# SiLU rows of the LayerNorm between the last gate blocks, and the side taps' sum copied into PSUM by ScalarE

### What does this kernel compute?

```python
def layernorm(x, g, b):
    xf = x.astype(jnp.float32)
    mu = jnp.mean(xf, axis=-1, keepdims=True)
    var = jnp.mean(jnp.square(xf - mu), axis=-1, keepdims=True)
    y = (xf - mu) * lax.rsqrt(var + EPS) * g.astype(jnp.float32) + b.astype(jnp.float32)
    return y.astype(x.dtype)

def mixer_a(u, w_in, conv_w, conv_b, ln_g, ln_b, w_out):
    a, b, z = jnp.split(u @ w_in, 3, axis=-1)
    glu = a * jax.nn.sigmoid(b)
    y = lax.conv_general_dilated(
        glu, conv_w[:, None, :], window_strides=(1,),
        padding=[(CONV_WIDTH - 1, 0)],
        dimension_numbers=('NWC', 'WIO', 'NWC'),
        feature_group_count=CONV_CH)
    y = jax.nn.silu(layernorm(y + conv_b, ln_g, ln_b))
    return (y * jax.nn.silu(z)) @ w_out
...
# reference(): layer 0
    u = rmsnorm(x, norm_g[i])
    h = x + mixer_a(u, w_in_a[j], conv_w[j], conv_b[j], ln_g[j], ln_b[j], w_out_a[j])
    ple_gate = jax.nn.sigmoid(rmsnorm(h, ple_norm_g[i]) @ w_ple_gate[i])
    h = h + ple_gate * (p[i] @ w_ple_proj[i])
    k_sh, v_sh = jnp.split(rmsnorm(h, kv_norm_g) @ w_kv, 2, axis=-1)
# layer 1: queries and a gate from one projection, three dilated causal
# attention groups over k_sh and v_sh, output projection, gated embedding add
```

### What does the change do?

One gate block more (11 instead of 10) is computed behind the channels, and 4 instead of 3 behind the statistics. ScalarE copies a channel's `part` into CONV (`seed`) once GpSimd's last add and the convolution of the channel before are done; all main taps of VectorE then accumulate in PSUM, where the first one used to read `part`. After the statistics ScalarE runs `ln_silu` of the first blocks ahead of the SiLU of the trailing gate blocks, which are spread between further rows (TRAIL_AT); gates run BEFORE_HI = 5 blocks ahead of high and low parts, so that the high part of a block is written in a later step, just ahead of the SiLU of a block eight further on; VectorE's order changes likewise. The load of a gate row moves from `ln_hi` to a place right behind the gate that frees its buffer.

```diff
--- before.py
+++ after.py
@@ -71,8 +71,9 @@
 
 WARM = 18
 LEAD = 3
-TRAIL = 10
-STATS_AT = 3
+TRAIL = 11
+STATS_AT = 4
+BEFORE_HI = 5
 FIRST = 2
 STAT_BEFORE = 2
 AHEAD = 3
@@ -131,8 +132,10 @@
 
 HI_WITH_KEY = {m: [n for n in ACT_HI if B_KQ <= n <= AT_KQ["q", 1, 3] and with_key(n) == m] for m in range(PAIRS)}
 
-TRAIL_LOW = {2 * AHEAD - 1 + i * AHEAD: n for i, n in enumerate(Z_LAST[TRAIL - STATS_AT:])}
-LEAD_AT = {AHEAD + (KT * (j + 1) - 1) // LEAD + 2: B_OUTA + PARTS + j for j in range(2 * LEAD - PARTS)}
+Z_AFTER = Z_LAST[TRAIL - STATS_AT:]
+TRAIL_AT = dict(zip((2, BEFORE_HI, BEFORE_HI + 2), Z_AFTER[1:]))
+TRAIL_LOW = {2 * AHEAD - 1 + i * AHEAD: n for i, n in enumerate(Z_AFTER)}
+LEAD_AT = {(KT * (j + 1) - 1) // LEAD + 3: B_OUTA + PARTS + j for j in range(2 * LEAD - PARTS)}
 
 
 
@@ -308,7 +311,7 @@
 
 
         GB, GA, GZ = bank(0, 2), bank(2, 2), bank(4, 2)
-        Z_BANKS = (4, 0)
+        LAST_Z = 4
 
         RAW_B, RAW_A = bank(4, 2), bank(6, 2)
         CONV = psum[:, 6 * BANK:6 * BANK + RUN]
@@ -344,6 +347,7 @@
         n_log, n_root, n_tmp, n_hi, n_lo = (sem(s) for s in ("n_log", "n_root", "n_tmp", "n_hi", "n_lo"))
         sig_ready, glu_ready, glu_pad, glu_halo, conv_step, y_ready = (
             sem(s) for s in ("sig_ready", "glu_ready", "glu_pad", "glu_halo", "conv_step", "y_ready"))
+        conv_seed = sem("conv_seed")
         z_ready, z_stored = sem("z_ready"), sem("z_stored")
         sums_zero, part_first, prod_ready, part_add, sq_ready, sum_add, sq_add = (
             sem(s) for s in ("sums_zero", "part_first", "prod_ready", "part_add", "sq_ready", "sum_add", "sq_add"))
@@ -383,6 +387,9 @@
         eps_row = SIG[:, 0:NK]
         gained = (raw_g, TMP)
 
+        def z_bank(i):
+            return (GZ, GB)[(TRAIL - 1 - i) % 2]
+
         def vec(col):
             return vecs[:, col:col + 1]
 
@@ -650,14 +657,14 @@
                     add_stat(ones_c[:, :], halves(sum_sq[:, :]), E2, True, True, ln_stat)
                 z = ORDER0[n][1]
                 pe.wait_ge(z_ready, z if i == 0 else z - 1)
-                z_gemm(n, (GZ, GB)[i % 2])
+                z_gemm(n, z_bank(i))
 
 
             pe.wait_ge(z_ready, CT - 1)
             for k in range(CT):
                 pe.wait_ge(yz_lo, k + 1)
                 for m in range(LEAD):
-                    if k == 0 and ACC[m] == Z_BANKS[(TRAIL - 1) % 2]:
+                    if k == 0 and ACC[m] == LAST_Z:
                         pe.wait_ge(z_ready, CT)
                     tile = k * LEAD + m
                     n = B_OUTA + tile // KT
@@ -982,8 +989,7 @@
             def first_product(c):
                 halo(c)
                 if c >= 2:
-
-                    act.wait_ge(conv_step, (c - 2) * (MAIN - 1) + 1)
+                    act.wait_ge(conv_seed, c - 1)
                 act.wait_ge(glu_halo, 2 * (c + 1))
                 act.activation(part[:, c % 2, :], tap(c % 2, 0), ACT.Identity, scale=vec(V_CW + c * TAPS),
                                bias=vec(V_CB + c)).then_inc(part_first, 1)
@@ -995,6 +1001,13 @@
                         act.wait_ge(part_add, g - 1)
                     act.activation(prod[:, g % 2, :], tap(c % 2, k), ACT.Copy,
                                    scale=vec(V_CW + c * TAPS + k)).then_inc(prod_ready, 1)
+
+            def seed(c):
+
+                act.wait_ge(part_add, (c + 1) * (SIDE - 1))
+                if c:
+                    act.wait_ge(y_ready, 2 * c)
+                act.activation(CONV, part[:, c % 2, :], ACT.Copy).then_inc(conv_seed, 1)
 
             def channel_square(c):
                 act.wait_ge(y_ready, 2 * (c + 1))
@@ -1043,6 +1056,7 @@
                 weights_hi(n + PARTS)
                 if c:
                     side_products(c - 1, *STAGES[2])
+                    seed(c - 1)
                 weights_hi(n + 1 + PARTS)
                 first_product(c)
                 side_products(c, *STAGES[0])
@@ -1055,10 +1069,11 @@
             for i, n in enumerate(Z_LAST[:TRAIL - STATS_AT]):
                 if i == TRAIL - STATS_AT - 1:
                     channel_square(CT - 1)
-                z_out(n, (GZ, GB)[i % 2])
+                z_out(n, z_bank(i))
                 if i < 2:
                     side_products(CT - 1, *STAGES[1 + i])
                 if i == 2:
+                    seed(CT - 1)
                     channel_square(CT - 2)
 
 
@@ -1094,22 +1109,28 @@
                 else:
                     act.wait_ge(gemm_done, B_OUTA)
                 act.activation(UK[:, c, :], Y[:, c, :], ACT.Copy).then_inc(yz_hi, 1)
+
+            def z_trail(n):
+                z_out(n, z_bank(Z_LAST.index(n)))
+
+
+            ln_silu(0)
+            ln_silu(1)
+            z_trail(Z_AFTER[0])
+            ln_silu(2)
+            for c in range(CT + BEFORE_HI):
+                if c in TRAIL_AT:
+                    z_trail(TRAIL_AT[c])
                 if c + 2 < CT:
+                    act.wait_ge(yz_ready, c + 1)
                     z_load(c + 2)
-
-            for i in range(TRAIL - STATS_AT, TRAIL - 1):
-                z_out(Z_LAST[i], (GZ, GB)[i % 2])
-            for c in range(AHEAD):
-                ln_silu(c)
-
-            for c in range(CT):
-                ln_hi(c)
+                done = c - BEFORE_HI
+                if done >= 0:
+                    ln_hi(done)
                 if c + AHEAD < CT:
                     ln_silu(c + AHEAD)
-                if c == 1:
-                    z_out(Z_LAST[-1], (GZ, GB)[(TRAIL - 1) % 2])
-                if c + AHEAD in LEAD_AT:
-                    weights_hi(LEAD_AT[c + AHEAD])
+                if done in LEAD_AT:
+                    weights_hi(LEAD_AT[done])
             act.dma_start(cos[:, :], cs_in[0]).then_inc(rope_in, 16)
             act.dma_start(sin[:, :], cs_in[1]).then_inc(rope_in, 16)
 
@@ -1405,21 +1426,19 @@
 
             def convolve(c):
                 dve.wait_ge(glu_ready, 2 * (c + 1))
-                dve.wait_ge(part_add, (c + 1) * (SIDE - 1))
-                if c:
-                    dve.wait_ge(y_ready, 2 * c)
+                dve.wait_ge(conv_seed, c + 1)
                 dve.wait_ge(glu_halo, 2 * (c + 1))
                 done = c * (MAIN - 1)
                 for t in range(MAIN):
                     j = SIDE + t
-                    src, acc = tap(c % 2, j), CONV if t else part[:, c % 2, :]
+                    src = tap(c % 2, j)
                     if t:
                         dve.wait_ge(conv_step, done + t)
                     if t < MAIN - 1:
-                        dve.scalar_tensor_tensor(out=CONV, in0=src, scalar=vec(V_CW + c * TAPS + j), in1=acc,
+                        dve.scalar_tensor_tensor(out=CONV, in0=src, scalar=vec(V_CW + c * TAPS + j), in1=CONV,
                                                  op0=ALU.mult, op1=ALU.add).then_inc(conv_step, 1)
                     else:
-                        for dst, s, a in zip((Y[:, c, 0:OWN], Y[:, c, NK - 1:OWN - 1:-1]), own_other(src), own_other(acc)):
+                        for dst, s, a in zip((Y[:, c, 0:OWN], Y[:, c, NK - 1:OWN - 1:-1]), own_other(src), own_other(CONV)):
                             dve.scalar_tensor_tensor(out=dst, in0=s, scalar=vec(V_CW + c * TAPS + j), in1=a,
                                                      op0=ALU.mult, op1=ALU.add).then_inc(y_ready, 1)
 
@@ -1451,14 +1470,13 @@
 
             for c in range(AHEAD):
                 ln_norm(c)
-            ln_gate(0)
-            ln_gate(1)
-            for c in range(CT):
+            for c in range(CT + BEFORE_HI):
+                if c < CT:
+                    ln_gate(c)
                 if c + AHEAD < CT:
                     ln_norm(c + AHEAD)
-                ln_low(c)
-                if c + 2 < CT:
-                    ln_gate(c + 2)
+                if c >= BEFORE_HI:
+                    ln_low(c - BEFORE_HI)
 
             def add_square(m, buf, squared, signal):
```

### What does the profiler show before the change?

The page is one execution under the profiler, slowest core; times in us unless marked ns, Lnnn a source line. Parts: engine busy times, 40 slices in busy tenths (PEclk is TensorE's granted clock), DMA queues, the critical chain, the costliest instruction groups (busy, mean ns, idle before and its releaser), DMA issues.

```text
span 1070.2 us, 12737 instructions; the slowest of 8 cores (1064.4 to 1070.2 us)
## 1 busy us (share of the span) xinstructions
PE 1007.3 (94%) x4918; PEld 851.1 (80%) x4918; DVE 760.5 (71%) x884; ACT 454.6 (42%) x601; POOL 640.6 (60%) x356
## 2 busy tenths in 40 slices
PE   6889999999999999998798999899999997899997
PEld 5668888887887878997788999899779995556553
DVE  3987999999999999995696012867210778778731
ACT  5554545446464545533452002422213454565422
POOL 1359697878797897976985454545333354555300
PEclk6999999999999999998899999999999998899999
DMA  8301112111121111156644212121221133333550
GB/s 252 98 21 60 54 59 73 53 45 57 57 73 40 54 59 61 67 162 193 184 136 129 77 60 79 41 78 60 62 75 43 58 118 99 118 116 121 182 191 21
DMA packets 27996, 95.90 MB, mean 90 GB/s; under 512 B 3360, under 2 KB 3872, under 8 KB 27808
## 3 DMA queue, kind: packets, MB, share of 16 engines
q1 hardware_dynamic: 22032, 77.33, 23.5%
q10 hardware_dynamic: 5904, 17.76, 5.2%
HBM read 88.79 MB, written 6.29 MB: 89 GB/s over the span
## 4 chain that ended last, share of the span: by engine, by line
PE 47%; DVE 30%; POOL 9%; issue 8%; ACT 3%; DMA 2%; DVEq 0%; SPq 0%; ACTq 0%; POOLq 0%
PE psum L573 31%; DVE psum L1419 15%; PE psum L718 6%; POOL part L489 5%; PE psum L831 3%; PE psum L754 2%; POOL W_lo L456 2%; DVE Y L1446 2%; PE psum L592 2%; DVE prob L1570 2%; DMA W_raw<-in_w 2%; PE psum L813 1%; DVE XN L1327 1%; PE psum L791 1%; POOL GLU L497 1%
## 5 line engine op out<-in xcount | busy, mean ns | idle before, releaser
L456 POOL TENSOR_TENSOR W_lo<-W_raw,W_hi 128x1024 fp32r<-128x1024 f32 x121 | 307.9, 2551 | 164.6 <-ACT W_hi L907 162.0
L573 PE MATMUL psum<-U,W_hi 128*128 128x512 f32 (+1 forms) x1536 | 385.5, 373 | 18.4 <-DVE U L1332 5.8
L1419 DVE SCALAR_TENSOR_TENSOR psum<-glu,vecs,psum 128x720 f32<-128x720 f32 x336 | 326.9, 973 | 11.9
L573 PEld LDWEIGHTS psum<-U,W_hi 128*128 128x128 f32 x1536 | 280.8, 191 | 65.9 <-DVE U L1332 8.1
L489 POOL TENSOR_TENSOR part<-part,prod 128x720 f32<-128x720 f32 x112 | 199.5, 1781 | 65.0 <-ACT prod L996 55.7
L573 PE MATMUL psum<-U,W_lo 128*128 128x512 f32 (+1 forms) x768 | 222.4, 371 | 0.0
L573 PEld LDWEIGHTS psum<-U,W_lo 128*128 128x128 f32 x768 | 143.2, 191 | 21.0
L996 ACT ACTIVATE prod<-glu,vecs 128x720 f32<-128x720 f32 x112 | 96.9, 890 | 86.7 <-POOL part L489 86.7
L573 PE MATMUL psum<-UK,W_hi 128*128 128x352 f32 x512 | 116.6, 330 | 15.1 <-ACT TMP L1012 6.1
L573 PEld LDWEIGHTS psum<-UK,W_hi 128*128 128x128 f32 x512 | 88.5, 192 | 18.6 <-DVE YR L1450 6.4
L907 ACT ACTIVATE W_hi<-W_raw 128x1024 fp32r<-128x1024 f32 x91 | 94.1, 1051 | 9.5 <-DMA W_raw<-in_w 7.5
(11 more groups left out here) (189 smaller groups left out, 1473.7 us busy)
## 6 DMA issues: line engine op xcount, KB each, us to landing
W_raw<-in_w SPq DMA_DIRECT2D x122, 512.0 KB, 3.7
W<-in_w SPq DMA_DIRECT2D x18, 512.0 KB, 6.2
z_dram<-TMP ACTq DMA_DIRECT2D x16, 352.0 KB, 2.3
cos<-z_dram ACTq DMA_DIRECT2D x8, 352.0 KB, 3.6
sin<-z_dram ACTq DMA_DIRECT2D x8, 352.0 KB, 3.8
H<-in_xkT ACTq DMA_DIRECT2D x1, 2816.0 KB, 13.1
XF<-in_xT ACTq DMA_DIRECT2D x4, 512.0 KB, 11.1
XF<-in_xT SPq DMA_DIRECT2D x4, 512.0 KB, 17.3
```

The lines of the kernel that those rows point to most:

```text
L456: pool.tensor_tensor(W_lo[:, n % PARTS, :], W_raw[:, n % RAWS, :], W_hi[:, n % PARTS, :].bitcast(F32), ALU.subtract).then_inc(w_split, 1)
L573: last = pe.matmul(acc[:, to:to + n_cols], w[:, n % PARTS, cols], xs, start=start and j == 0, stop=stop and j == 2)
L1419: dve.scalar_tensor_tensor(out=CONV, in0=src, scalar=vec(V_CW + c * TAPS + j), in1=acc, op0=ALU.mult, op1=ALU.add).then_inc(conv_step, 1)
```

### How long did it take before?

| | |
|---|---|
| time, median of 3 runs (lowest to highest) | 1087.45 us (1072.38 to 1184.24) |
| profiled execution: time, span of its slowest core | 1071.98 us, 1070.2 us |
| spans of the 8 cores in it | 1064.4 to 1070.2 us |
| busy over the span: PE, DVE, ACT, POOL | 94%, 71%, 42%, 60% |
| 250 to 350 us: busy PE, DVE | 97.84 and 96.15 of 100 us |
| statistics products on PE (L592) | 492.57 to 497.60 us |
| the two gate blocks (96 products) that follow | 16.07 us from 497.61 |
| end of the first three output blocks (chain) | 583.05 us |
| mean granted TensorE clock, 480:490, 490:500, 500:520, 520:540 | 1.00, 0.66, 1.00, 0.83 |

### Did it help?

Run time went down by 0.66%.

The ratio of the kernel after to the kernel before is 0.9934, 95% interval [0.9908, 0.9960]: about 7 us less of 1072. The forecast was 10 us less. Over 20 executions of each kernel the lowest time was 1065.63 us (before 1071.45) and the median 1068.86 us (before 1077.02); the ratio is taken without the executions that are some per cent longer on one die. The profiled execution has a span of 1065.0 us (before 1070.2).

What follows compares the result with a forecast made beforehand. VectorE's convolution was to bound until about 490 us, then the norm-to-low-part chain. Statistics at 494.5 plus 31 plus 45 is 571 against 583; with 2 us of leftover waits, 10 us gained: 1062 against 1072 us, range 1054 to 1075.

Steps and rivals of the forecast that it cites:

- What the copy saves: Convolution, first main step of each channel: 0.97 us from PSUM instead of 1.41 us, 16 x 0.44 = 7.0 us less.
- What the copy exposes: Convolution: copy exposed 0.6 to 1 us in five channels with a gate block, about 4 us, plus about 1 us in the last.
- TensorE waits longer ahead of the statistics with one block less: Before the statistics: with one gate block (8 us) less there, TensorE waits longer than the present 3.6 us.
- VectorE's 12.1 us for SiLU and TensorE's 6.1 us for the last gate's SiLU go: After the statistics: SiLU rows go first, ending the first gate multiply's 12.1 us wait and TensorE's 6.1 us wait.
- nearly all idle time goes with them: LayerNorm to first output blocks: nearly all of TensorE's 11 us (6.1 for SiLU, 4.9 for low parts) goes.
- 2 us of leftover waits: Statistics to first output blocks: waiting allowed beyond 31 us of gate blocks and 45 us of output products, 2 us.
- The price of the moved block, 8 us: After the statistics: the gate block moved there from before them costs TensorE 8 us.
- the gain of the order: After the statistics: SiLU rows first and five channels gated ahead remove nearly all of 11 us of TensorE waits.

### Why was the prediction right in its direction and wrong in size?

The forecast was 10 us less: 3 us from the convolution and 7 us from the stretch between the LayerNorm's statistics and the first three output blocks. Measured were 7 us less, all of it from the convolution (6.8 us), and nothing from that stretch (0.7 us more). That the total came within 3 us of the forecast is luck: the first term was 3.8 us too small and the second 7.7 us too large. The main cause is that VectorE's first main tap no longer reads two operands from SBUF: with the copy of the side sum into PSUM alone, the rest of the kernel as before, the convolution (measured from its first gating product) ends 6.1 us earlier, the first output blocks 6.4 us earlier, and the ratio is 0.9907 [0.9865, 0.9949], no worse than the 0.9934 [0.9908, 0.9960] of the whole change. With all of the change but the copy the output blocks are done 0.7 us earlier.

- **What the copy saves, forecast 7.0 us: too small.** The price of the step that reads the side sum was taken from four steps of a 100 us stretch, mean 1.41 us. Over all 16 the mean is 1.77 us, since the step has two cases: 0.97 us with GpSimd idle (eight times), 2.63 to 2.77 us (seven times) or 1.41 us (once) beside a GpSimd instruction. Sixteen steps at 0.97 us instead of 28.3 us in all save 12.7 us.
- **What the copy exposes, forecast about 5 us (five channels that follow a gate block, and the last): right.** The idle time ahead of VectorE's taps grew from 17.9 to 23.6 us, 5.7 us. Each of the five channels waits 0.63 to 0.67 us, the last 1.6 us more than before; the 0.9 us more ahead of the first channel were not forecast. The convolution gained 6.8 us, where 2 to 4 were forecast.
- **TensorE waits longer ahead of the statistics with one block less: wrong.** It waited 2.8 us, before 3.6 us. With the block left there and the copy made it waited 3.5 us: TensorE had room for it. Moving it away gave 0.7 us of the convolution, the wait for one exposed copy.
- **VectorE's 12.1 us for SiLU and TensorE's 6.1 us for the last gate's SiLU go: right; that nearly all idle time goes with them: wrong, and this is the step that failed.** Before, 85.4 us passed from the end of the statistics to the end of the first three output blocks (497.61 to 583.05). The forecast had 78 us: 31 us of gate blocks, 45 us of output products, and 2 us of leftover waits, added from 494.5 us on. Measured on the slowest core were 87.7 us (489.84 to 577.51). Four gate blocks at 7.77 us are 31.1 us. The output products are 288 in the code, and 126 of them took 20.65 us where nothing held them, so 288 make an estimated 47.2 us. The other 9.4 us hold 2.8 us of waiting for the last gate's SiLU, 3.2 us for low parts and an estimated 1.8 us of lower clock (mean granted 0.91 over the 20 us from 520 to 540 us); 2 us were forecast for all.
- **New waits took the place of the old.** VectorE's wait of 12.1 us for SiLU became 0.7 us, but a gate row from DRAM made it wait 5.9 us, and high parts, which ScalarE wrote only after it had waited for a later gate product, 5.2 us. With the 2.8 MB reload that shared the DMA queue issued later, the wait for gate rows fell to 1.3 us in that group and ScalarE's 4.0 us for a gate store went, but the output blocks came only 0.3 us earlier. With the reload left as it was and ScalarE's high part ahead of the wait for the later gate product, the 5.2 us fell to 1.3 and the output blocks came 1.5 us earlier.
- **The price of the moved block, 8 us, and the gain of the order were treated as two independent terms; they are not.** From the first product of the statistics to the output blocks the kernel with the copy took 89.7 us in the old order with three blocks behind the statistics, 96.5 with four, 89.6 in the new order with three and 90.8 with four. The order is worth 5.7 us with four blocks and 0.1 us with three. The new order gates five blocks before the first high part, so TensorE gets its first low part later (517.0 instead of 512.3 us with three blocks on the same core) and its last earlier (564.2 instead of 567.6). The moved block fills the gap and little more.

What stays open is why three quite different arrangements (old order with three blocks, new order with three and with four) all take 89.6 to 90.8 us from the statistics to the output blocks. One common limit is not shown. In the old order TensorE waits for low parts until 72 products are left, in the new order its last 126 products run without a wait, and what it loses lies earlier. VectorE's rate next to GpSimd can be behind both, as a gate product took 2.39 us beside GpSimd and 0.89 us without, but no run took GpSimd's work out of this stretch, so it is argued and not shown.

### What carries over to other kernels?

Price an operation by all its instances and look at the spread before the mean: minimum 0.97 and maximum 2.77 us of one form say that something else decides, and the timeline of the other engine names it. Where a VectorE operation on a critical chain takes both inputs from SBUF beside a busy GpSimd, try a copy of one input into PSUM by an idle engine, placed beside other work: here 0.78 us of ScalarE per channel took 1.7 to 1.8 us off each of the seven long steps. An order that works ahead delays the first result that the next engine needs; count when the first comes as well as the last, and move work only out of a stretch where it costs more than where it goes.

### What did the runs show of the hardware?

The same VectorE instruction with both inputs in SBUF took 0.97 us or 2.63 to 2.77 us. In each of the seven long ones, and in the one of 1.41 us, it lasted until about 0.8 us after GpSimd's low part had ended, while steps with one input in PSUM stayed at 0.973 us (962 to 976 ns in all 352). The gate product after the statistics shows it too (timeline of the kernel after, VectorE):

```profile
531.22 2.39 DVE L1465 TENSOR_TENSOR Y<-Y,cos 128x704 f32<-128x704 f32 x1
533.53 0.87 DVE L1460 TENSOR_TENSOR Y<-Y,psum 128x704 f32<-128x704 f32 x1
...
535.70 0.89 DVE L1465 TENSOR_TENSOR Y<-Y,sin 128x704 f32<-128x704 f32 x1
```
```profile
530.51 2.35 POOL L537 TENSOR_TENSOR Y<-Y,SIG 128x704 f32<-128x704 f32 x1
542.78 2.41 POOL L463 TENSOR_TENSOR W_lo<-W_raw,W_hi 128x1024 fp32r<-128x1024 f32 x1 [9.92 <-ACT W_hi L914]
```

The gate product that begins inside GpSimd's instruction of 530.51 takes 2.39 us, the one at 535.70, with GpSimd idle until 542.78, 0.89 us. The blocking can last over several GpSimd instructions: with the copy, the moved block and the old order, a gate product begun at 514.88 took 7.97 us while GpSimd ran four instructions in a row, to 522.1 us. It was so on three of the eight cores; on the other five no gate product took over 3.1 us.

```profile
514.88 7.97 DVE L1453 TENSOR_TENSOR Y<-Y,cos 128x704 f32<-128x704 f32 x1 [18.86 <-ACT Y L1094]
```
```profile
514.75 2.41 POOL L457 TENSOR_TENSOR W_lo<-W_raw,W_hi 128x1024 fp32r<-128x1024 f32 x1
517.12 4.98 POOL L531 TENSOR_TENSOR Y<-Y,SIG 128x704 f32<-128x704 f32 x3
```

And a small transfer came in behind a large one of the same queue: a gate load of 352 KB took 8.7 us while 2.8 MB issued 8 us ahead of it were still under way, and at most 5.1 us with that reload issued later.
